# A chunked state-space scan with its output products turned to feature rows, two heads to the two column halves of the array

## What was changed

The intra-chunk product swaps its operands: x is now the stationary side (64 columns for a head) and the weighted decay matrix the moving side, so the output comes out as features x tokens, and the two heads of a 128-feature tile go to partitions 0 to 63 and 64 to 127 of one PSUM tile. The carried part accumulates into the same tile: the state of the head is stationary, and C, multiplied per head by exp(cum) beforehand, is moving. For that ScalarE takes one more exponential of 128 x 1024 a chunk and VectorE one more product of 128 x 1024; VectorE's two output steps in `combine` and TensorE's four transposes of `y_back` fall away for the prompt's chunks. `add_skip` reads the tile directly, and two PSUM tiles take turns. The first load of sample states is issued later, since the scaled C has its place. The chunk of sample tokens is computed as before.

```diff
+        cdec = [at("cdec0", [P, HG, P], off=scan0), at("cdec1", [P, HG, P], off=T0 + 8192)]
...
-        DSTEPS = [2] + [4] * 7 + [2]
+        DSTEPS = [1] + [2] * 8
...
                     ins.then_inc(exp_done, 1)
+                    if 1 <= c < NT:
+                        act.activation(cdec[c % 2][:, :, :], cumrow[c % 2][:, :, :], ACT.Exp).then_inc(el_done, 1)
...
-                load_s0(0)
                 load_s0(1)
...
+                    if c == NT - 2:
+                        load_s0(0)
...
+                def weigh_c(c):
+
+                    dve.wait_ge(el_done, g * EL + 2 * c)
+                    dve.tensor_tensor(cdec[c % 2][:, :, :], cdec[c % 2][:, :, :],
+                                      bc[:, 1, c * P:(c + 1) * P].unsqueeze(1).to_broadcast([P, HG, P]), ALU.mult).then_inc(w_done, 1)
...
                     if c == 0:
-                        dve.tensor_copy(ytok[:, :], A[2][:, :]).then_inc(d_step, 1)
                         dve.tensor_copy(st[:, :], A[4][:, :]).then_inc(d_step, 1)
                         return
-                    dve.tensor_tensor(heads(ytok[0:n, :]), heads(A[3][0:n, :]),
-                                      tokg[0:n, c, 3, :].unsqueeze(2).to_broadcast([n, HG, 64]), ALU.mult).then_inc(d_step, 1)
...
+                    dve.wait_ge(el_done, g * EL + 2 * c + 1)
+                    dve.tensor_tensor(heads(st[:, :]), heads(st[:, :]),
+                                      elg[:, c % 2, :].unsqueeze(2).to_broadcast([P, HG, 64]), ALU.mult).then_inc(d_step, 1)
                     dve.wait_ge(d_step, b + 1)
-                    dve.tensor_tensor(ytok[0:n, :], ytok[0:n, :], A[2][0:n, :], ALU.add).then_inc(d_step, 1)
...
+                    dve.tensor_tensor(st[:, :], st[:, :], A[4][:, :], ALU.add).then_inc(d_step, 1)
...
                     weigh(c + 1)
+                    if c + 1 < NT:
+                        weigh_c(c + 1)
                     if c + 2 < NCH:
                         seg(c + 2)
...
-                    for h in range(HG):
-                        pe.matmul(A[2][0:n, h * 64:h * 64 + 64], dec[c % 2][0:n, h, 0:n], xtok[0:n, h * 64:h * 64 + 64],
-                                  start=True, stop=True)
...
                     if c:
                         pe.wait_ge(d_step, g * DSUM + sum(DSTEPS[:c]))
-                        pe.matmul(A[3][:, :], bc[:, 1, o:o + n], st[:, :], start=True, stop=True)
+                    for m in range(XT):
+                        y = [A[2 + c % 2][64 * s:64 * s + 64, m * P:(m + 1) * P] for s in range(2)]
+                        for s in range(2):
+                            h = 2 * m + s
+                            pe.matmul(y[s], xtok[:, h * 64:h * 64 + 64], dec[c % 2][:, h, :], start=True, stop=c == 0)
+                        for s in range(2 if c else 0):
+                            h = 2 * m + s
+                            pe.matmul(y[s], st[:, h * 64:h * 64 + 64], cdec[c % 2][:, h, :], start=False, stop=True)
                     pe.matmul(A[4][:, :], bcb[:, 0:P], xe[:, :], start=True, stop=True).then_inc(b_ready, 1)
...
-                    if c:
-                        y_back(c - 1)
```

More of the change, by code:

```diff
@@ L423, in trunk @@
         assert all(sum(n for part in COPIES for g, _, n in part if g == gr) == ROWS[gr] - DS for gr in range(NG))
-        DSTEPS = [2] + [4] * 7 + [2]
+        DSTEPS = [1] + [2] * 8
         DSUM = sum(DSTEPS)
+        EL, WD = 2 * NT - 1, NCH + NT - 1
         def chunk(c):
@@ L1051, in decay @@
                     if c + 2 < NCH:
-                        act.wait_ge(el_done, g * NT + c + 1)
+                        act.wait_ge(el_done, g * EL + 2 * c + 1)
                         load_cumrow(c + 2)
@@ L1584, in combine @@
                     b = g * DSUM + sum(DSTEPS[:c])
-                    if c < NT:
-                        dve.wait_ge(b_ready, g * NT + c + 1)
+                    if c == NT:
+                        dve.tensor_tensor(heads(ytok[0:n, :]), heads(A[3][0:n, :]),
+                                          tokg[0:n, c, 3, :].unsqueeze(2).to_broadcast([n, HG, 64]), ALU.mult).then_inc(d_step, 1)
+                        dve.wait_ge(d_step, b + 1)
+                        dve.tensor_tensor(ytok[0:n, :], ytok[0:n, :], A[2][0:n, :], ALU.add).then_inc(d_step, 1)
+                        return
@@ L1587, in combine @@
+                    dve.wait_ge(b_ready, g * NT + c + 1)
                     if c == 0:
-                        dve.tensor_copy(ytok[:, :], A[2][:, :]).then_inc(d_step, 1)
                         dve.tensor_copy(st[:, :], A[4][:, :]).then_inc(d_step, 1)
                         return
-                    dve.tensor_tensor(heads(ytok[0:n, :]), heads(A[3][0:n, :]),
-                                      tokg[0:n, c, 3, :].unsqueeze(2).to_broadcast([n, HG, 64]), ALU.mult).then_inc(d_step, 1)
[L1593 to L1596, removed]
+                    dve.wait_ge(el_done, g * EL + 2 * c + 1)
@@ L1597, in combine @@
+                    dve.tensor_tensor(heads(st[:, :]), heads(st[:, :]),
+                                      elg[:, c % 2, :].unsqueeze(2).to_broadcast([P, HG, 64]), ALU.mult).then_inc(d_step, 1)
                     dve.wait_ge(d_step, b + 1)
-                    dve.tensor_tensor(ytok[0:n, :], ytok[0:n, :], A[2][0:n, :], ALU.add).then_inc(d_step, 1)
-                    if c < NT:
-                        dve.wait_ge(d_step, b + 3)
-                        dve.tensor_tensor(st[:, :], st[:, :], A[4][:, :], ALU.add).then_inc(d_step, 1)
+                    dve.tensor_tensor(st[:, :], st[:, :], A[4][:, :], ALU.add).then_inc(d_step, 1)
@@ L1603, in add_skip @@
                 def add_skip(c):
                     o, n = chunk(c)
-                    dve.wait_ge(y_ready, g * NCH + c + 1)
+                    if c == NT:
+                        dve.wait_ge(y_ready, g + 1)
+                    else:
+                        dve.wait_ge(b_ready, g * NT + c + 1)
+                    y = A[0] if c == NT else A[2 + c % 2]
                     for m in range(XT):
                         ins = dve.scalar_tensor_tensor(out=xs[:, m, o:o + n], in0=xs[:, m, o:o + n],
-                                                       scalar=ecd[:, m, DB:DB + 1], in1=A[0][:, m * n:(m + 1) * n],
+                                                       scalar=ecd[:, m, DB:DB + 1], in1=y[:, m * n:(m + 1) * n],
@@ L2253, in by_token @@
                         pe.wait_ge(conv_done, g * 6 + 6)
-                    if c >= 2:
-                        pe.wait_ge(yev_done, g * NCH + c - 1)
                     if c == NT:
@@ L2266, in scan @@
                     o, n = chunk(c)
-                    pe.wait_ge(w_done, g * NCH + c + 1)
+                    pe.wait_ge(w_done, g * WD + (WD if c == NT else 2 * c + 1))
                     pe.wait_ge(xe_done, g * NCH + c + 1)
+                    if c >= 2:
+                        pe.wait_ge(yev_done, g * NCH + c - 1)
                     if c == NT:
                         alone(pe)
-                    for h in range(HG):
-                        pe.matmul(A[2][0:n, h * 64:h * 64 + 64], dec[c % 2][0:n, h, 0:n], xtok[0:n, h * 64:h * 64 + 64],
-                                  start=True, stop=True)
-                    if c == NT:
+                        for h in range(HG):
+                            pe.matmul(A[2][0:n, h * 64:h * 64 + 64], dec[c % 2][0:n, h, 0:n], xtok[0:n, h * 64:h * 64 + 64],
+                                      start=True, stop=True)
                         return
@@ L2277, in scan, with y_back @@
                         pe.wait_ge(d_step, g * DSUM + sum(DSTEPS[:c]))
-                        pe.matmul(A[3][:, :], bc[:, 1, o:o + n], st[:, :], start=True, stop=True)
-                    pe.matmul(A[4][:, :], bcb[:, 0:P], xe[:, :], start=True, stop=True).then_inc(b_ready, 1)
[L2281 to L2287, removed]
+                    for m in range(XT):
[6 more added lines that the diff above has]
+                            pe.matmul(y[s], st[:, h * 64:h * 64 + 64], cdec[c % 2][:, h, :], start=False, stop=True)
+                    pe.matmul(A[4][:, :], bcb[:, 0:P], xe[:, :], start=True, stop=True).then_inc(b_ready, 1)
+                def y_back():
+                    pe.wait_ge(d_step, g * DSUM + DSUM)
+                    alone(pe)
                     for m in range(XT):
-                        mm = pe.transpose(A[0][:, m * n:(m + 1) * n], ytok[0:n, m * P:(m + 1) * P], ident[0:n, 0:n])
+                        mm = pe.transpose(A[0][:, m * NS:(m + 1) * NS], ytok[0:NS, m * P:(m + 1) * P], ident[0:NS, 0:NS])
                     mm.then_inc(y_ready, 1)
@@ L2296, in group @@
                     z_part(3 + c)
-                    if c:
-                        y_back(c - 1)
                     if c == NT:
+                        pe.wait_ge(d_step, g * DSUM + sum(DSTEPS[:NT]))
                         for m in range(XT):
@@ L2325, in group @@
                         pe.wait_ge(cmbm, g * 3 + 3)
```

(3 more changed lines are left out.)

## The program it belongs to

```python
def step(s, inp):
    xc, dtc, bc, cc = inp
    cum = jnp.cumsum(dtc * a, axis=1)
    seg = cum[:, :, None] - cum[:, None, :]
    decay = jnp.exp(jnp.where(causal[None, :, :, None, None], seg, -jnp.inf))
    cb = jnp.einsum('btgn,bsgn->btsg', cc, bc)
    w = cb[..., None] * decay * dtc[:, None]
    y = jnp.einsum('btsgh,bsghp->btghp', w, xc)
    y = y + jnp.einsum('btgn,bghpn->btghp', cc, s) * jnp.exp(cum)[..., None]
    to_end = jnp.exp(cum[:, -1:] - cum) * dtc
    s = jnp.exp(cum[:, -1])[..., None, None] * s + jnp.einsum('bsgh,bsghp,bsgn->bghpn', to_end, xc, bc)
    return s, y
...
y = y + d_skip[:, :, None] * xs.astype(jnp.float32)
```

## Baseline

| | |
|---|---|
| time, median of 3 runs | 3031.47 us (3030.12 to 3035.07) |
| span of the profiled execution | 3030.6 us |
| TensorE matmul busy | 2904.0 us (96%) |
| VectorE busy | 1387.1 us (46%) |
| ScalarE busy | 801.4 us (26%) |
| GpSimd busy | 801.9 us (26%) |
| share of TensorE in the chain of work that ended last | 89% |
| TensorE busy from 420 to 530 us (scan of one group) | 109.75 of 110.00 us, granted clock 1.00 |

### One profiled run, no edit

The page is one execution under the profiler, slowest core; times in us unless marked ns, Lnnn a source line. Parts: engine busy times, 40 slices in busy tenths (PEclk is TensorE's granted clock), DMA queues, the critical chain, the costliest instruction groups (busy, mean ns, idle before and its releaser), DMA issues.

```text
span 3030.6 us, 45822 instructions
## 1 busy us (share of the span) xinstructions
PE 2904.0 (96%) x17461; PEld 2688.8 (89%) x17461; DVE 1387.1 (46%) x2423; ACT 801.4 (26%) x1948; POOL 801.9 (26%) x546
## 2 busy tenths in 40 slices
PE   7999999999999999999999996779999999999997
PEld 6989998899899889899999983339999999999997
DVE  5465556545564654122232325668643333333334
ACT  4443144224313430232323332212420000000004
POOL 2333233322322232321211200024032232222322
PEclk9999999999999999999999997889999999999998
DMA  5535334334424352111313128795011111111111
GB/s 172 168 93 178 95 118 147 105 118 130 158 69 144 111 169 97 38 50 43 87 50 87 50 72 231 218 283 183 24 42 49 43 42 45 47 43 42 50 47 64
DMA packets 334133, 302.99 MB, mean 100 GB/s; under 512 B 26320, under 2 KB 302336, under 8 KB 332328
## 3 DMA queue, kind: packets, MB, share of 16 engines
q1 hardware_dynamic: 249464, 243.09, 26.4%
q10 hardware_dynamic: 84456, 56.93, 6.2%
HBM read 250.81 MB, written 102.91 MB: 117 GB/s over the span
## 4 chain that ended last, share of the span: by engine, by line
PE 89%; DVE 3%; DMA 2%; issue 2%; ACT 2%; POOL 1%; ACTq 1%; DVEq 0%; SPq 0%; POOLq 0%
PE ps L2127 24%; PE ps L2129 23%; PE ps L2128 23%; PE ps L2388 2%; PE ps L2272 2%; PE ps L2409 2%; PE ps L2493 1%; PE ps L2330 1%; PE ps L2327 1%; PE ps L2400 1%; PE ps L2279 1%; PE ps L2278 1%; PE ps L2534 1%; PE ps L2477 1%; DMA wraw<-in_w_out_dram 1%
## 5 line engine op out<-in xcount | busy, mean ns | idle before, releaser
L2127 PE MATMUL ps<-hH,wH 128*128 128x368 f32 (+1 forms) x2208 | 744.5, 337 | 7.4 <-POOL wL L761 2.2
L2129 PE MATMUL ps<-hH,wL 128*128 128x368 f32 (+1 forms) x2208 | 726.0, 329 | 0.0
L2128 PE MATMUL ps<-hL,wH 128*128 128x368 f32 (+1 forms) x2208 | 725.4, 329 | 0.0
L759 POOL CAST wH<-wraw 128x1024 fp32r<-128x1024 f32 (+1 forms) x178 | 199.3, 1120 | 1615.2 <-PE ps L2129 1286.6
L2127 PEld LDWEIGHTS ps<-hH,wH 128*128 128x128 f32 x2208 | 417.5, 189 | 45.5 <-issue 35.2
L761 POOL TENSOR_TENSOR wL<-wraw,wH 128x1024 fp32r<-128x1024 f32 (+1 forms) x178 | 439.6, 2469 | 14.3
L2128 PEld LDWEIGHTS ps<-hL,wH 128*128 128x128 f32 x2208 | 418.0, 189 | 0.5
L2129 PEld LDWEIGHTS ps<-hH,wL 128*128 128x128 f32 x2208 | 417.3, 189 | 0.0
L2127 PE MATMUL ps<-mH,wH 128*128 128x368 f32 (+1 forms) x1128 | 371.7, 329 | 3.2 <-issue 3.2
L2128 PE MATMUL ps<-mL,wH 128*128 128x368 f32 (+1 forms) x1128 | 370.2, 328 | 0.0
L2129 PE MATMUL ps<-mH,wL 128*128 128x368 f32 (+1 forms) x1128 | 370.0, 328 | 0.0
(11 more groups left out here) (394 smaller groups left out, 4627.2 us busy)
## 6 DMA issues: line engine op xcount, KB each, us to landing
wraw<-in_w_in_dram SPq DMA_DIRECT2D x92, 512.0 KB, 4.2
wraw<-in_w_up_dram SPq DMA_DIRECT2D x44, 512.0 KB, 3.8
ssdcr<-cum_scr ACTq DMA_DIRECT2D x32, 512.0 KB, 5.4
out_dram<-in_cache_kv_w_dram SPq DMA_DIRECT2D x16, 960.0 KB, 5.5
smkraw<-in_cache_kv_w_dram SPq DMA_DIRECT2D x45, 256.0 KB, 6.8
wraw<-in_w_down_dram SPq DMA_DIRECT2D x22, 512.0 KB, 3.6
smkraw<-in_cache_kv_w_dram SPq DMA_DIRECT2D x9, 1024.0 KB, 6.0
smvraw<-in_cache_kv_w_dram SPq DMA_DIRECT2D x35, 256.0 KB
```

Source lines behind the costliest of these rows:

```text
L759: pool.tensor_copy(hi, a).then_inc(w_hi, 1)
L2127: pe.matmul(dst, hi, cols(mH[:, k, :], c), start=k == 0, stop=False)
L2128: pe.matmul(dst, hi, cols(mL[:, k, :], c), start=False, stop=False)
L2129: last = pe.matmul(dst, lo, cols(mH[:, k, :], c), start=False, stop=k == kt - 1)
```

## On the chip

The kernel now needs 0.74% more time.

The changed kernel takes 3052.82 us (median of 4 runs, 3046.33 to 3055.64) beside 3030.8 us for the kernel before in the same comparison: a ratio of 1.0074, with a 95% interval of 1.0062 to 1.0086. It is slower, by 22 us. The span of its profiled execution is 3053.9 us, beside 3030.6 us before.

A forecast was written before the change was run, and what follows sets the result against it. TensorE was taken to bound the scan; 0.45 us from each of 28 chunks and 1.0 us from each of the four first ones (12.6 + 4, about 17 us) gave 3014 us, range 2994 to 3038 us.

The forecast's parts named there:

- That TensorE bounds the scan: In the scan, TensorE is busy without a gap at full clock; VectorE and ScalarE results are ready about a microsecond early.
- TensorE's saving: Per chunk of the scan, 3.1 us removed from TensorE against new products and change of shape: 0.7 us saved.
- the column halves overlap as the row halves do: New scan products on TensorE overlap like the attention's two row halves (0.70 us for 1024 columns), taking about 2.2 us.
- the change of shape: TensorE's switch of matmul shape in each chunk, put at 0.2 us on top of the new products.
- 3.5 us for the same 4096 columns one after the other: New products on TensorE without overlap, priced from the state product's 1.08 us; the change would then lose 0.4 us.
- column halves that don't overlap: Rival on TensorE, or weight loads queue: each chunk 0.3 to 0.4 us longer, about 3041 us; chance of slower 0.18.
- two-chunk loop: In the scan, ScalarE copies x late and `weigh` starts late: about 8.3 us a chunk, against 8.7 us before.
- the forecast's own sizes for the two additions: Per chunk, VectorE gets one step of 1.31 us and ScalarE about 1.0 us more behind its exponentials.

## Looking back

### Why the prediction was wrong

The forecast was 3014 us, a gain of 17 us; measured were 3052.8 us, a loss of 22 us (ratio 1.0074, interval 1.0062 to 1.0086).

**The main cause.** The change put one exponential of 128 x 1024 on ScalarE and one product of 128 x 1024 on VectorE into a ring of these two engines that goes round once a chunk: `weigh`, scaling of C, next segment step, exponentials, copies, next `weigh`. With them a chunk takes 9.8 us in the mean of the first group, where it took 8.8, and TensorE, which needs about 7.7 us a chunk, waits for the scaled C in each of 28 chunks, seven in each of four groups (38.9 us in total). With the same instructions in another order, so that both additions stand where their engines were idle, the mean chunk took 7.73 us and the kernel 2997.4 us, 1% less than the kernel before; with the additions alone and the old products the kernel took 3057.3 us.

**That TensorE bounds the scan** held for the kernel before (busy 109.75 of 110 us) and was carried over to the changed one, where it no longer held. A busy share tells nothing of how near the next limit is; that stood in the timeline before. In one round of 8.78 us ScalarE was idle for 0.95 us before its copy of x, and `weigh` stood for 0.9 us more behind `combine`. So the ring had about 1.9 us to spare, and the change put 2.94 us into it: 1.99 us for the scaling of C and 0.95 us for the exponential, from start to start.

**TensorE's saving** was put at 0.7 us a chunk and was larger. The forecast priced the new products at 2.2 us if the column halves overlap as the row halves do, and 0.2 us for the change of shape; together they took 1.90 us. Its 3.5 us for the same 4096 columns one after the other is low: the product with the state took 0.92 us from start to start for 1024 columns, which makes 3.7 us, and 2.4 us with the overlap. From TensorE's first instruction behind the z part to the next chunk's transposes of x it was 3.94 us before and 2.86 us after, at the full clock, a saving of 1.08 us. The way in which the forecast feared a loss, column halves that don't overlap (3041 us), did not happen.

**The step that failed** is the ring. The forecast saw that ScalarE copies late and `weigh` starts late, but called it a two-chunk loop that closes in 8.3 us a chunk; it doesn't list the terms of the 8.3 us. The next segment step stands behind `weigh` and the scaling of C in VectorE's order, and the next copy behind the exponentials of that step, so the ring closes in one chunk. With the forecast's own sizes for the two additions it would have been 6.85 us (the rest of the ring, from a round of 9.79 us after the change, less the scaling's 1.99 and the exponential's 0.95) plus 1.31 and 1.0, which is 9.2 us and more than the 8.8 us of before: no gain could be left. The run with GpSimd's work cut to one head shows this almost alone: scaling of C at 1.31 us, 8.96 us a chunk, 3028.5 us, ratio 1.0008.

**A term that was mis-sized** made it a loss. VectorE's scaling of C was taken at 1.31 us, from `weigh`, which has the same shape. It took 2.07 us in the changed kernel. GpSimd's scaling of x (L785) is released by the same ScalarE copy as `weigh`; in the chunk of 8.78 us before it took 1.04 us, and after the change 2.08 us. By the starts and lengths in the trace, it gets on only when `weigh` has ended, and then VectorE's next product stands until GpSimd is done. Moved away from it, the scaling took 1.21 us and the segment step in its place 2.07 us. The Trainium skill, in the page "SBUF — State Buffer", section "SBUF: two separate sides", says that a VectorE instruction with two SBUF inputs and a GpSimd instruction that reads SBUF contend for a shared port: the one that starts first holds it for its whole instruction, and the other waits. The traces here agree, with 2.08 us beside 1.04 on GpSimd and 2.07 beside 1.21 on VectorE. With GpSimd's scaling of x cut to one head, the kernel was 20 to 24 us faster, so this collision was about the size of the whole measured loss. It stood in the trace of the kernel before: in the second chunk of the first group, `weigh` too was released by ScalarE's copy, and there GpSimd's scaling and VectorE's product behind `weigh`, the segment step, were long as well.

```profile
160.13 1.23 DVE L1575 TENSOR_TENSOR ssde<-ssde,ssdbcb 128x1024 f32<-128x1024 f32 x1 [0.37 <-ACT ssdbcb L1039]
160.18 2.08 POOL L783 TENSOR_TENSOR ssdxe<-ssdxtok,tokg 128x512 f32<-128x512 f32 x1 [5.06 <-ACT ssdbcb L1039]
161.27 2.06 DVE L1544 TENSOR_TENSOR ssde<-ssdcr,smask 128x1024 f32<-128x1024 f32 x1
```

**The lower clock** was not forecast. After waits of about 2 us TensorE ran part of some scans at a lower granted clock (0.70 in the mean from 190 to 195 us, between the levels 1.2 and 2.4 GHz), as these rows of the changed kernel show, where the same four instructions take 0.66 us instead of 0.39:

```profile
191.65 0.39 PE L2299 MATMUL ps<-cdec,ssdst 128*64 128x128 f32 x4
...
193.86 0.66 PE L2299 MATMUL ps<-cdec,ssdst 128*64 128x128 f32 x4
```

It cost next to nothing there: with spare matmuls in the gaps the clock was back at 1.00 and the kernel still took 3050.1 us. In the kernel before with only the side work added (3057.3 us) it did count: there the old products took 2.90 us instead of 1.90 after a wait, and ScalarE's copy waited 2.34 us for TensorE.

### What to carry to other kernels

Before moving work from a bound engine to others that look idle, follow their instructions from one round of the loop to the same instruction of the next round, through both engines' program orders, and add up the starts; that sum, not their busy share, says how much they can take. If the sum comes near the period, put the new work where its engine waits in the ring, ahead of the wait that releases the next round; here that alone was worth about 50 us. And price a VectorE product with two SBUF inputs by whether GpSimd is released by the same event.

### What the runs showed of the hardware that was not expected

Float32 matmuls with 64 stationary columns in the two column halves overlapped almost fully: four instructions of 128 moving columns every 0.22 us, so 4096 columns in 1.90 us with the change of shape, where 2 x 512 columns over the whole array took 0.92 us from start to next start, 3.7 us for as many. The Trainium skill, in "TensorE: Matmul & The Clock Gate", section "Part 3: Packing small matmuls — row/col tiling", gives 2.38 times for three column tiles of 32 stationary and 512 moving columns. For two tiles, 3.7 over 1.90 us is 1.9 times here.

A GpSimd instruction of 128 x 64 took 1.33 us when it started 0.05 us after a VectorE product of 1.22 us with two SBUF inputs. Its length says when VectorE let it go, and little of its own work: an eighth of the elements saved 0.75 us of the 2.08.
